# Seven-product (Strassen-Winograd) form of gate, up and down in both middle blocks, with the weight sums shared by VectorE and GpSimd

### What does this kernel compute?

```python
def hybrid_layer(x, ...):
    ...
    x = x + merged @ w_o
    u = causal_dwconv(rms_norm(x, norm2_g) @ w_up, ffn_conv_w) + ffn_conv_b   # w_up: 1024 x 5632, 3 taps
    u_gate, u_val = jnp.split(u, 2, axis=-1)
    return x + (jax.nn.silu(u_gate) * u_val) @ w_down                         # w_down: 2816 x 1024
```

### What does the change do?

Gate, up and down of L0 and L1 (but for the first block pair, `up0`) are packed in quarters and computed in the seven-product form, and the loops of gate and up are written out. `mix` of the middle blocks leaves VectorE the first operation (two differences at once, 1024 wide) and gives GpSimd the two that follow (512 wide); in the third block VectorE keeps all three. TensorE waits for each part on its own. A slot is free after the third product and when the last sum has been made. ScalarE makes the first convolution tap; VectorE keeps the other two, and its two gate operations become 512 wide. The sums of the activations are made by VectorE, those of `xn` once and those of `hf` in three parts (`hidden_sums`, behind turns 7, 9 and 10). In `boundary` ScalarE waits for the residual in pairs of tiles.

```diff
         pl(n + "o", "w_o_2", l, 2, 2, 8, seq(0))
         pl(n + "up0", "w_up_2", l, 1, 2, 8, two(0, FFN))
-        pl(n + "up", "w_up_2", l, 10, 2, 8, two(256, FFN + 256))
-        add(n + "down", "w_down_2", l, its=2, n=6, size=None, part=down_part)
+        add(n + "up", "w_up_2", l, its=10, n=2, size=2048,
+            part=lambda w, it, q: quarters(w, FFN * q + 256 * it + 256, range(4), 4))
+        add(n + "down", "w_down_2", l, its=4, n=3, size=None, part=down_quarters)
     pl("C.mqk0", "w_in_3", 0, 1, 2, 8, seq(3072))
     pl("C.mqk", "w_in_3", 0, 1, 2, 8, seq(3584))
     pl("C.mv", "w_in_3", 0, 1, 2, 8, seq(4096))
...
     return quarters(w, 256 * it, DOWN_PAIRS[q], 11)
 
 
-FAST = ("C.up", "C.down")
+FAST = ("L0.up", "L0.down", "L1.up", "L1.down", "C.up", "C.down")
...
@@ -432,6 +433,7 @@
         tmp = sb("tmp", [P, 4, TA])
         small = sb("small", [P, 64])
         half_b = sb("half_b", [P, 16])
+        p1c, partial = sb("p1c", [P, 2, P]), sb("partial", [P, 3, P])
         decay = sb("decay", [P, 8 * 8])
         zero = sb("zero", [P, 4])
         gains_f = decay[:, 56:64]
...
@@ -499,6 +501,11 @@
         yc = cp[:, :, 0:S]
         xg_l, xg_f = ya, qk0[:, 0:ND, :]
         sq_f = sg[:, 0:ND, :]
+        flat = lambda a: a.rearrange("p n t -> p (n t)")
+        mixed_l = [flat(h_res[:, :, :])[:, 0:SLOT], flat(mg)]
+        sums_of = lambda a: a.rearrange("p (s k t) -> p s k t", s=4, t=P)
+        sum_up_l, both_l = sums_of(flat(scp)[:, 0:16 * P]), iq0[:, 0:2, :]
+        sum_down_l = sums_of(arena[:, 8 * (2 * S + CK - 1) + 24 * S:][:, 0:44 * P])
 
         at[0] = 0
         rqk0, rqk = area(8, S), area(8, S)
...
@@ -608,6 +627,9 @@
                     n = e.value(f"blocks{slot}", e.count[f"blocks{slot}"])
                     e.count[f"blocks{slot}"] += 1
                     sp.wait_ge(sems[f"slot_done{slot}"], n)
+                    if held[slot]:
+                        sp.wait_ge(*e.at(("mixed", held[slot])))
+                    held[slot] = (*stage.split("."), i, q) if stage in FAST else None
                     sp.dma_start(ring[:, slot, 0:size],
                                  wstream[:, bass.ds(at_col + off + i * sum(sizes[stage]), size)]
                                  ).then_inc(sems[f"landed{slot}"], 16)
...
+            def fast_block(block, key, plain, sums, first=True, last=True, held=None, ready=None):
+
...
@@ -730,18 +742,35 @@
                 product("x", 2, w[:, 3], lambda k: plain(1, k, 0))
                 pe.wait_ge(*e.at((sums, "sum", 3)))
                 product("x", 1, w[:, 2], lambda k: acts_of(sums, 3, k)).then_inc(
-                    *e.done("main_done", ("pe", (key, "x")) if last else None))
+                    *e.done(f"slot_done{slot}", ("pe", (key, "x")) if last else None))
                 claim("y")
-                pe.wait_ge(*e.at(("mixed", block)))
-                product("y", 1, m[:, 0], lambda k: acts_of(sums, 0, k), opens=True).then_inc(*e.done(f"slot_done{slot}"))
+                pe.wait_ge(*e.at(("mix1", block)))
+                product("y", 1, m[:, 0], lambda k: acts_of(sums, 0, k), opens=True)
                 pe.wait_ge(*e.at((sums, "sum", 2)))
                 product("y", 2, m[:, 1], lambda k: acts_of(sums, 2, k))
+                pe.wait_ge(*e.at(("mix2", block)))
                 product("y", 3, m[:, 2], lambda k: acts_of(sums, 1, k))
+                pe.wait_ge(*e.at(("mixed", block)))
                 product("y", 0, m[:, 3], lambda k: plain(1, k, 1)).then_inc(
                     *e.done("main_done", ("pe", (block, "t"))))
                 if last:
                     e.counts.events["pe", (key, "y")] = e.counts.events["pe", (block, "t")]
                 return banks
+
+            def fast_ffn(L, hidden, pairs):
+
+                for it in range(10):
+                    for q in range(2):
+                        fast_block((L, "up", it, q), (L, "up", it, q),
+                                   lambda h, k, t: xn[:, 4 * h + k, P * t:P * t + P], (L, "up"),
+                                   ready=normed(L + ".n2") if (it, q) == (0, 0) else None)
+                for it in range(pairs):
+                    held = None
+                    for r, ks in enumerate(DOWN_PAIRS):
+                        held = fast_block((L, "down", it, r), (L, "down", it),
+                                          lambda h, k, t: hidden[:, 11 * h + ks[k], P * t:P * t + P], (L, "down", r),
+                                          first=r == 0, last=r == 2, held=held,
+                                          ready=[(L, "hf", 10 if r == 2 else 7 + 2 * r)] if it == 0 else None)
...
@@ -993,8 +1022,7 @@
                 blocks(L + "attn", 8, lambda k: ya[:, k, :], S, ready=[(L + "ya", h) for h in range(8)])
                 out_product(L + "o", lambda k: mg[:, k, :], S, ready=merged(L + "attn"))
                 unscaled(L + "up0", [L + "n2"], xg_f, S)
-                blocks(L + "up", 8, x256, S, ready=normed(L + "n2"))
-                down_product(L + "down", lambda k: hf[:, k, :], S, [(L + "hf",)])
+                fast_ffn(f"L{l}", hf, 4)
...
@@ -1250,6 +1267,12 @@
                         for t in range(2):
                             out_of((stage, q, t), tile(sg, first + 4 * i + 2 * q + t), func=ACT.Tanh, scale=0.5,
                                    event=(stage, "th", q, t))
+
+            def first_product(key, n):
+
+                act.wait_ge(*e.at(("pe", (key, "x"))))
+                b = e.bank_of((key, "x"))
+                act.activation(p1c[:, n % 2, :], psum[b][:, 0:P], ACT.Copy).then_inc(*e.step((key, "p1")))
 
             for l in range(2):
                 L = f"L{l}."
...
@@ -1317,18 +1340,28 @@
                     act.wait_ge(*e.at((L + "conv0", 0, t)))
                     act.activation(ft[:, t, :], fo[:, t, :], ACT.Tanh, scale=0.5).then_inc(*e.step((L + "ft0", t)))
                 act.wait_ge(*e.at((L + "hf0",)))
-                with e.turns(L + "up", 10) as i:
+                F = f"L{l}"
+                for it in range(10):
                     for q in range(2):
+                        first_product((F, "up", it, q), q)
+                        for part in ("c11", "c12", "c22"):
+                            act.wait_ge(*e.at(((F, "up", it, q), part)))
+                        if it:
+                            act.wait_ge(*e.at((F, "hf", it)))
                         for t in range(2):
-                            act.wait_ge(*e.at_turn_before((L + "conv", q, t)))
-                            out_of((L + "up", q, t), ffp[:, 2 * q + t, 2:S + 2], event=(L + "ffp", q, t))
+                            j = NF * q + 2 * it + 2 + t
+                            act.activation(fo[:, 2 * q + t, :], ffp[:, 2 * q + t, 0:S], ACT.Identity,
+                                           scale=G(f"ffn_conv_w_2.{l}", 3 * j),
+                                           bias=G(f"ffn_conv_b_2.{l}", j)).then_inc(*e.step((F, "tap", it, q, t)))
                     for t in range(2):
-                        act.wait_ge(*e.at((L + "conv", 0, t)))
-                        act.activation(ft[:, t, :], fo[:, t, :], ACT.Tanh, scale=0.5).then_inc(*e.step((L + "ft", t)))
+                        act.wait_ge(*e.at((F, "conv", it, 0, t)))
+                    act.activation(flat(ft), flat(fo[:, 0:2, :]), ACT.Tanh, scale=0.5).then_inc(*e.step((F, "ft", it)))
+                for it in range(4):
+                    first_product((F, "down", it), it)
                 if l == 0:
-                    boundary(L + "down", "L1.n1", x_res, "norm1_g_2.1", xg_l)
+                    boundary(F, "L1.n1", x_res, "norm1_g_2.1", xg_l, 2)
                 else:
-                    boundary(L + "down", "C.n1", x_res, "norm1_w_3", xg_c)
...
@@ -1439,7 +1466,28 @@
                         pool.wait_ge(*e.at((key, "part", j - 1)))
                     acc = squares[:, 0, 0:S]
                     pool.tensor_tensor(out=acc, in0=acc, in1=squares[:, j, 0:S], op=ALU.add).then_inc(*e.step(event))
-            for key in ("L0.n2", "L1.n1", "L1.n2", "C.n1", "C.n2"):
+
+            def mix(block):
+
+                slot, turn = order[f"{block[0]}.{block[1]}", block[2], block[3]]
+                size = pairs_of(block) * P
+                w, m = ring[:, slot, :], mixed_of(block)
+                pool.wait_ge(sems[f"landed{slot}"], 16 * turn)
+                pool.wait_ge(*e.at(("mix1", block)))
+                pool.tensor_tensor(out=m[:, 2 * size:3 * size], in0=m[:, size:2 * size], in1=w[:, 0:size],
+                                   op=ALU.add).then_inc(*e.step(("mix2", block)))
+                pool.wait_ge(*e.at(("mix2", block)))
+                pool.tensor_tensor(out=m[:, 3 * size:4 * size], in0=w[:, 3 * size:4 * size],
+                                   in1=m[:, 2 * size:3 * size], op=ALU.subtract).then_inc(*e.step(("mixed", block)))
+
+            for L in ("L0", "L1"):
+                if L == "L1":
+                    gather("L1.n1", S, sq)
```

(178 more changed lines are left out.)

66 lines of the change are left out of this document (9 added, 57 removed).

### Where does the old version spend its time?

One profiled execution on the slowest core, in us unless ns is written; L12 is line 12 of the kernel. 1 busy time (PEld: TensorE's weight loads), 2 busy tenths in 40 slices (PEclk: granted clock), 3 DMA queues, 4 the chain that ended last, 5 costly groups with the idle time before them and its releaser, 6 DMA issues.

```text
span 2143.5 us, 29709 instructions
## 1 busy us (share of the span) xinstructions
PE 2119.8 (99%) x10538; PEld 1832.4 (85%) x10538; DVE 906.1 (42%) x2393; ACT 381.4 (18%) x944; POOL 33.3 (2%) x52
## 2 busy tenths in 40 slices
PE   8999999999999999999999999999999999999998
PEld 6658788888888888888888888888888888889998
DVE  4133434963342255301991453155501023318772
ACT  2231421112111111100121112111101114311000
POOL 0000010000000000000000000000000000000000
PEclk9999999999999999999999999999999999999999
DMA  5304434434343444444443343444444432344543
GB/s 202 117 20 136 136 135 146 140 118 137 124 140 129 151 146 154 152 157 142 143 139 132 122 138 118 153 142 157 156 143 152 137 137 99 108 150 159 175 168 128
DMA packets 42269, 296.81 MB, mean 138 GB/s; under 512 B 4800, under 2 KB 4928, under 8 KB 8512
## 3 DMA queue, kind: packets, MB, share of 16 engines
q1 hardware_dynamic: 42176, 295.55, 40.3%
HBM read 294.48 MB, written 1.05 MB: 138 GB/s over the span
## 4 chain that ended last, share of the span: by engine, by line
PE 97%; DVE 1%; DMA 1%; ACT 0%; issue 0%; SPq 0%; ACTq 0%; DVEq 0%
PE bank L647 96%; DMA ring<-wstream 1%; PE bank L646 1%; DVE arena L1454 0%; DVE arena L1778 0%; DVE arena L1771 0%; ACT arena L1101 0%; DVE tmp L1774 0%; ACT arena L1205 0%; DVE xn L1471 0%; DVE tmp L1459 0%; ACT arena L1157 0%; DVE arena L1699 0%; DVE arena L1691 0%; DVE arena L2115 0%
## 5 line engine op out<-in xcount | busy, mean ns | idle before, releaser
L647 PE MATMUL bank<-xn,ring 128*128 128x256 f32 (+2 forms) x4896 | 1037.3, 373 | 0.5 <-DMA ring<-wstream 0.5
L647 PEld LDWEIGHTS bank<-xn,ring 128*128 128x128 f32 x4896 | 904.2, 190 | 127.9 <-issue 3.7
L647 PE MATMUL bank<-arena,ring 128*128 128x256 f32 (+3 forms) x3462 | 734.8, 372 | 12.6 <-DMA ring<-wstream 10.7
L647 PEld LDWEIGHTS bank<-arena,ring 128*128 128x128 f32 x3462 | 632.0, 191 | 106.6 <-DMA ring<-wstream 12.1
L1101 ACT ACTIVATE arena<-bank 128x256 f32 (+5 forms) x360 | 142.0, 398 | 971.9 <-PE bank L647 850.5
L1454 DVE SCALAR_TENSOR_TENSOR arena<-arena,par (+2 forms) x712 | 299.8, 480 | 24.5 <-DVE arena L2010 3.2
L647 PE MATMUL bank<-arena 128*128 128x128 f32 (+9 forms) x832 | 141.7, 318 | 2.8 <-DVE arena L2119 1.9
L647 PEld LDWEIGHTS bank<-arena 128*128 128x128 f32 (+5 forms) x832 | 108.2, 189 | 27.6 <-issue 17.9
L1454 DVE SCALAR_TENSOR_TENSOR x_res<-bank,x_res 128x256 f32<-128x256 f32 x42 | 17.8, 425 | 224.2 <-PE bank L647 224.2
L1454 DVE SCALAR_TENSOR_TENSOR arena<-arena,bank 128x256 f32<-128x256 f32 (+3 forms) x60 | 24.4, 423 | 138.8 <-ACT arena L1101 122.9
L1124 ACT ACTIVATE arena<-x_res,par 128x256 f32<-128x256 f32 x40 | 20.3, 508 | 296.4 <-DVE x_res L1454 296.4
(11 more groups left out here) (196 smaller groups left out, 980.1 us busy)
## 6 DMA issues: line engine op xcount, KB each, us to landing
ring<-wstream SPq DMA_DIRECT2D x262, 1024.0 KB, 4.8
ring<-wstream SPq DMA_DIRECT2D x15, 768.0 KB, 4.2
cst<-consts SPq DMA_DIRECT2D x1, 2616.0 KB, 15.2
ring<-wstream SPq DMA_DIRECT2D x4, 512.0 KB, 3.8
h_res<-tokens SPq DMA_DIRECT2D x2, 544.0 KB, 5.5
out<-arena SPq DMA_DIRECT2D x1, 1024.0 KB, 4.0
ring<-wstream SPq DMA_DIRECT2D x2, 384.0 KB, 3.1
ring<-wstream SPq DMA_DIRECT2D x2, 288.0 KB, 2.7
```

The lines of the kernel that those rows point to most:

```text
L647: return pe.matmul(o, lhs, rhs, start=start, stop=stop, skip_group_check=True)
```

### How fast was the old version?

| what | value |
|---|---|
| time, median of 3 runs | 2145.76 us (2143.68 to 2146.35) |
| profiled execution | 2145.23 us, span 2143.5 us, granted clock 0.995 |
| PE busy | 2119.8 us (99%), 10538 matmul records |
| PEld busy | 1832.4 us (85%) |
| DVE busy | 906.1 us (42%) |
| ACT busy | 381.4 us (18%) |
| POOL busy | 33.3 us (2%) |
| chain of waits that ended last | PE 97%, DVE 1%, DMA 1% |
| HBM read | 294.48 MB, 138 GB/s mean |

### What happened to the run time?

Slower: a run takes 1.2% more time than it did.

The changed kernel takes 2170.89 us (2169.88 to 2171.68, 4 runs), the kernel before 2146.06 us beside it: a ratio of 1.0116, interval 1.0099 to 1.0134. It is slower by 25 us, about 12.3 us in each middle block, and the two make up the difference of the spans: from the first product of gate and up to the first product on the normalised input of the next stage, L0 took 229.6 us before (746.44 to 976.00) and takes 241.9 us now (746.10 to 988.00). Gate and up alone went from 138.1 to 153.5 us. The parts around the middle blocks differ by under 2 us each, and these differences cancel.

What follows compares the result with a forecast made beforehand. VectorE, held up by GpSimd, was taken to bound gate and up. Per middle block 29 - 7.6 + 9 - 1 + 1.5, about 30 us; both, 60 us: 2205 us, range 2130 to 2240.

Steps and rivals of the forecast that it cites:

- the slower pairs: Gate and up: 16.2 us of VectorE per pair, 162 us with about 5 us of sums on top, 29 us more than before.
- less 1 us: Deduction of 1 us in the sum per middle block, for what is already in VectorE's order.
- this loss at about 4 us: Gate and up: VectorE loses about 4 us per pair to GpSimd's four additions, estimated at 5.2 us.
- VectorE's own need for a pair: Gate and up: VectorE 11.2 us busy per pair, some 12.3 with the gaps, against 12.4 us of TensorE; hidden sums extra.
- The bound without interference: If the engines don't disturb each other: VectorE bounds gate and up near 128 us instead of 138; time 2131 us.
- TensorE's saving: Each middle block: seven-product blocks 6.2 us against 6.9 us plain, saving about 21 us, 14 of it in gate and up.
- the forecast 7.6 us: Down of each middle block: saves 7.6 us.
- The start stall: Start of gate and up: first subtraction stands behind the convolution of tile 0, so TensorE stalls about 9 us.
- The end: End of each middle block: adds 1.5 us.

### Why was the prediction wrong?

The prediction said 2205 us, in a range of 2130 to 2240 us. The direction, slower, came true, and so did the mechanism, VectorE held up by GpSimd's weight sums. The size was more than double: 59 us forecast, 25 us measured. Gate and up of a middle block were forecast 37 us longer (29 us for the slower pairs, 9 us for a stall at the start, less 1 us) and are 15.3 us longer (138.1 us before, 153.5 us now). What follows speaks of ring blocks, one load of weights each, and of a pair of them, one of gate and one of up.

**The main cause of the measured outcome** is that GpSimd's weight sums hold VectorE up, so that VectorE and not TensorE sets the pace of gate and up. With GpSimd's two sums per ring block turned into writes that read nothing, and all else the same, the kernel took 2128.5 us instead of 2170.9 us, and was 0.8% faster than the kernel before. The reads cost 42 us and turn a gain of 17 us into a loss of 25 us. One ring block of the changed kernel, from its timeline (L1903 the weight difference, L1502 convolution steps and then the gate, L1477 and L1480 GpSimd's sums, L669 TensorE):

```profile
858.11 1.22 DVE L1903 TENSOR_TENSOR arena<-ring 128x1024 f32<-128x1024 f32 x1
...
859.25 3.70 DVE L1502 SCALAR_TENSOR_TENSOR arena<-arena,par 128x256 f32<-128x256 f32 x4
859.48 1.39 POOL L1477 TENSOR_TENSOR arena<-arena,ring 128x512 f32<-128x512 f32 x1 [3.65 <-DVE arena L1903]
...
860.94 1.33 POOL L1480 TENSOR_TENSOR arena<-ring,arena 128x512 f32<-128x512 f32 x1
862.87 0.68 DVE L1502 SCALAR_TENSOR_TENSOR arena<-arena 128x512 f32<-128x512 f32 x1
...
868.38 3.75 PE L669 MATMUL bank<-xn,ring 128*128 128x128 f32 x16 [4.06 <-DVE arena L1886]
```

The four steps from 859.25 hold up VectorE until 862.87: 3.62 us, where the kernel with memsets needs 1.58 us. So a ring block loses 2.04 us, a pair 4.1 us of the 5.4 us that GpSimd reads. A pair then takes VectorE 14.25 us, from one recombination to the one two ring blocks on, against the 12.5 us that TensorE needs:

```profile
1486.44 0.28 DVE L1878 TENSOR_TENSOR arena<-bank,p1c 128x128 f32<-128x128 f32 x1
...
1500.69 0.28 DVE L1878 TENSOR_TENSOR arena<-bank,p1c 128x128 f32<-128x128 f32 x1
```

The prediction put this loss at about 4 us. No row showed it, so the size was a guess, and it came out right. The Trainium skill, "SBUF — State Buffer", Who interferes with whom, says that an instruction of VectorE with two SBUF inputs contends with one of GpSimd that reads SBUF and not with one that only writes, and that one with at most one SBUF input, outside the two-port modes, doesn't contend. All three parts show in the runs: a convolution step takes 923 ns in the mean where GpSimd reads and 479 ns where it writes memsets, and the recombinations, with one operand in PSUM and one in SBUF, keep their 0.28 to 0.42 us beside GpSimd's reads.

**The step that failed** is VectorE's own need for a pair: "11.2 us busy, some 12.3 with the gaps". The measured pair of 14.25 us less the 4.1 us lost leaves 10.2 us; in the kernel with memsets VectorE is busy for 39.87 us in 50 us, the time of four pairs, so for 10.0 us per pair. The prediction added up the durations of 22 instructions and put 1.1 us of gaps between them. In the timelines it is mostly the other way: the record of an operation runs on while the next has begun, unless that one waits for its result.

```profile
865.04 0.69 DVE L1921 TENSOR_TENSOR arena<-arena 128x512 f32<-128x512 f32 x1
865.76 0.69 DVE L1923 TENSOR_TENSOR arena<-arena 128x512 f32<-128x512 f32 x1
866.37 0.69 DVE L1924 TENSOR_TENSOR arena<-arena 128x512 f32<-128x512 f32 x1
866.97 0.28 DVE L1878 TENSOR_TENSOR arena<-bank,p1c 128x128 f32<-128x128 f32 x1
867.17 0.28 DVE L1881 TENSOR_TENSOR partial<-bank,p1c 128x128 f32<-128x128 f32 x1
```

The operation at 865.76 needs the one before it and starts 0.03 us after its end. The next, which doesn't, starts after 0.61 us of the 0.69 us; the two of 0.28 us start 0.20 us apart, and the 1024-wide difference of 1.22 us is followed after 1.14 us. The Trainium skill, "Perfetto Trace Analysis", Optimizing Scalar/DVE Operations, says that the write-acknowledgement half of a profiled latency overlaps with the next instruction; the rows agree, with 0.08 us of overlap. The pair came to 16.2 us in the prediction and is 14.25 us: over ten pairs and two middle blocks 39 us, more than the 34 us by which the sum was off; the smaller saving in down went the other way.

**The bound without interference** was misread for the same reason. The prediction had VectorE as the bound of gate and up, at 128 us, even if the two engines didn't disturb each other. With memsets TensorE is busy for 50.00 of 50 us in gate and up and VectorE for 39.87 us, so there TensorE is the bound. The time that the prediction gave for this case, 2131 us, is near the measured 2128.5 us, with the wrong engine as the bound.

**TensorE's saving** of about 21 us per middle block was right as the price of the work: a seven-product ring block runs in 6.25 us and a plain one in 6.9 us. Down took 76.3 us before (352 of 384 records in 83.2 us) and takes 71.5 us now (899.57 to 971.11): it gave 4.8 us of the forecast 7.6 us, as it starts at half clock (1.7 us) and waits for GpSimd's sums (0.38 us, and 0.14 us a little later).

**The start stall** was forecast at 9 us and measured at 8.88 us in both middle blocks. With the first weight difference made ahead of the convolution of tile 0, TensorE still stood for 5.0 us, and the kernel gained about 4 us per middle block (2163.1 us); where GpSimd only writes, the same edit left 3.9 us and gained 5.4 us (2128.5 to 2117.7 us). Both gains are near to what the stall lost. What a stall that is gone altogether would be worth in the changed kernel wasn't measured. **The end** was forecast at 1.5 us: the first ring block of the next stage takes 8.85 us instead of 7.07 us, 1.8 us more. So a middle block's 12.3 us are 15.3 us in gate and up, less 4.8 us in down, and 1.8 us at the end.

**The other way to divide the work** shows the trade in one number. With all three weight sums on VectorE its operations grow by 2.7 us per pair and the 4.1 us of loss disappear, which would make 12.85 us; measured are 13.07 us per pair and 2143.2 us, the same as the kernel before within its interval (0.9981 to 1.0001).

**A part that the prediction left out** is the clock behind each stall. The windows of the changed kernel (the seventh figure behind the window is the granted clock's share; 0.5 is 1.2 GHz of 2.4), after TensorE's waits of 4.1, 3.6 and 8.9 us, and in an undisturbed stretch:

```profile
868.30:872.00 3.70, 3.62 (x17) 3.65 (x18) 3.61 (x5) 1.25 (x3) 1.89 (x2) 0.50 0.02 4
899.50:904.00 4.50, 4.43 (x25) 4.46 (x26) 4.41 (x5) 1.25 (x3) 2.66 (x2) 0.62 0.00 0
757.80:761.00 3.20, 3.19 (x16) 3.20 (x17) 1.21 (x2) 0.00 (x0) 3.08 (x2) 0.55 0.02 5
765.00:790.00 25.00, 25.00 (x226) 25.00 (x226) 23.25 (x36) 5.72 (x14) 9.79 (x8) 1.00 0.50 174
```

The ring block behind the wait of 4.06 us begins with 3.75 us for its first 16 records instead of 1.95 us. Over the three stalls of L0 TensorE's work takes 5.6 us longer by this (4.28 for 2.84 us, 3.75 and 1.72 for 1.95 and 1.06 us, 4.51 for 2.84 us). By the waits most of it is hidden. Behind the stall of 8.88 us VectorE stands for another 1.8 us until a load has landed that was issued when GpSimd's sums had ended, at 761.3 us, so a faster TensorE would have gained nothing there. Behind the 4.06 us VectorE waits for nobody, so TensorE would only have stood longer at the end of gate and up. That leaves the 1.7 us at the start of down among the 12.3 us by which a middle block is longer. No run changes the clock alone.

### What carries over to other kernels?

Giving GpSimd elementwise work on SBUF operands isn't free for VectorE: here 5.4 us of GpSimd's reads cost VectorE 4.1 us, where doing the same weight sums itself costs it 2.7 us. Before handing work over, look at what VectorE does at that moment; its operations on PSUM were not disturbed, those on two SBUF operands were, and writes of GpSimd disturbed neither. When an engine is to be nearly filled, take its need from start-to-start times of consecutive instructions, not from the sum of their durations.

### What did the runs show of the hardware that was not expected?

Where VectorE has two SBUF operands and GpSimd reads SBUF, VectorE and GpSimd exclude each other for a whole instruction, and the one that is running finishes first. Of four convolution steps behind a weight difference the first took 0.48 us, the second and third 1.49 us each and ended 0.26 to 0.28 us after a sum of GpSimd, the fourth was undisturbed. The second, in the timeline of the changed kernel (GpSimd's sum ran from 859.48 to 860.87):

```profile
859.64 1.49 DVE L1502 SCALAR_TENSOR_TENSOR arena<-arena,par 128x256 f32<-128x256 f32 x1
```

GpSimd takes its turn between two of VectorE's back-to-back instructions: its sums took 1.38 and 1.33 us there, 1.27 us with nothing beside them. It happens the other way round too: GpSimd's first sum in L1, at 1436.94 us, took 2.09 us, beside a difference of VectorE that had started at 1436.68 us and took 1.22 us. A memset of GpSimd over the same 512 columns takes 0.52 us.

TensorE's granted clock was at its lower level, 1.2 GHz, for a part of the 3 to 4.5 us behind each wait of 3.5 us and more in these runs (shares of 0.50 to 0.64; those of the changed kernel, 0.50, 0.62 and 0.55, stand above). In the kernel with all weight sums on VectorE the 3 us behind a wait of 2.05 us had a share of 0.65 (3.04 us for 16 records instead of 1.95 us), and those behind a wait of 1.98 us a share of 1.00. Behind waits of 1.3 us the same 16 records took 2.02 us.
